# Gate weight sums of the second layer divided between VectorE and GpSimd, with the steps around them reordered

**Profile.** How to read it: one execution, slowest core, us unless ns; L and a number is a source line. 1 busy time by engine, 2 the same in 40 slices (tenths; PEclk the granted TensorE clock), 3 DMA queues, 4 the chain that set the end, 5 groups by cost and what they waited for, 6 DMA issues and landing times.

```text
span 1058.4 us, 12135 instructions
## 1 busy us (share of the span) xinstructions
PE 903.5 (85%) x4874; PEld 515.1 (49%) x4874; DVE 499.3 (47%) x781; ACT 258.4 (24%) x630; POOL 156.4 (15%) x107
## 2 busy tenths in 40 slices
PE   8999999999999999999989999954574846665677
PEld 6665645668888857545444463422131413131232
DVE  6899899836622445689795643210020202020121
ACT  4585978414421012402132120000000000000000
POOL 0887686830000000000000000000000000000000
PEclk9999999999999999999999999977797888787898
DMA  9444243252247353525229849999999999999998
GB/s 372 193 159 159 80 159 150 95 195 91 80 183 291 148 199 123 193 82 224 92 82 379 344 181 430 428 440 436 428 432 429 436 436 433 431 436 432 434 417 337
DMA packets 20629, 292.97 MB, mean 277 GB/s; under 512 B 6624, under 2 KB 7648, under 8 KB 9952
## 3 DMA queue, kind: packets, MB, share of 16 engines
q1 hardware_dynamic: 20432, 292.23, 67.2%
q10 hardware_dynamic: 144, 0.00, 0.0%
HBM read 291.18 MB, written 1.05 MB: 276 GB/s over the span
## 4 chain that ended last, share of the span: by engine, by line
PE 57%; DMA 28%; DVE 8%; issue 2%; ACT 2%; POOL 2%; SPq 0%; DVEq 0%; POOLq 0%; ACTq 0%
DMA mem<-in_experts 27%; PE psum L343 8%; PE psum L334 7%; PE psum L1742 7%; PE psum L350 7%; PE psum L2160 6%; PE psum L2289 3%; PE psum L2314 3%; PE psum L1005 2%; PE psum L2143 1%; PE psum L1769 1%; PE psum L1759 1%; PE psum L1800 1%; DVE mem L2422 1%; PE psum L1774 1%
## 5 line engine op out<-in xcount | busy, mean ns | idle before, releaser
L1742 PE MATMUL psum<-mem 128*32 128x512 f32 x1016 | 137.3, 691 | 70.8 <-DMA mem<-in_experts 70.8
L334 PE MATMUL psum<-mem,hT 128*128 128x512 f32 x288 | 126.3, 594 | 0.0
L1742 PEld LDWEIGHTS psum<-mem 128*32 128x32 f32 x1016 | 34.9, 124 | 159.4 <-issue 81.5
L334 PEld LDWEIGHTS psum<-mem,hT 128*128 128x128 f32 x288 | 55.7, 196 | 63.6 <-issue 63.5
L1908 DVE SCALAR_TENSOR_TENSOR mem<-mem,psum 128x512 f32<-128x512 f32 x8 | 5.5, 689 | 163.6 <-ACT mem L1624 163.6
L1769 PE MATMUL psum<-mem 128*32 128x512 f32 x244 | 38.0, 755 | 46.4 <-DMA mem<-in_experts 45.0
L350 PE MATMUL psum<-hT,mem 128*128 128x256 f32 x256 | 57.6, 382 | 0.0
L1622 ACT ACTIVATE mem<-psum 128x256 f32<-128x256 f32 x8 | 3.1, 384 | 220.1 <-PE psum L1750 220.1
L343 PE MATMUL psum<-hT,mem 128*128 128x256 f32 x256 | 56.7, 380 | 0.0
L343 PEld LDWEIGHTS psum<-hT,mem 128*128 128x128 f32 x256 | 48.2, 190 | 8.0 <-issue 1.5
L350 PEld LDWEIGHTS psum<-hT,mem 128*128 128x128 f32 x256 | 48.0, 190 | 7.0
(11 more groups left out here) (425 smaller groups left out, 1508.5 us busy)
## 6 DMA issues: line engine op xcount, KB each, us to landing
mem<-in_front SPq DMA_DIRECT2D x37, 2048.0 KB, 8.4
mem<-in_experts SPq DMA_DIRECT2D x14, 2048.0 KB, 12.4
mem<-in_experts SPq DMA_DIRECT2D x7, 4096.0 KB, 22.8
mem<-in_wo_units SPq DMA_DIRECT2D x2, 2048.0 KB, 15.1
mem<-in_experts SPq DMA_DIRECT2D x4, 1024.0 KB, 10.0
mem<-in_experts SPq DMA_DIRECT2D x3, 512.0 KB, 28.6
con<-in_constants SPq DMA_DIRECT2D x1, 1035.0 KB, 18.0
xn<-in_first SPq DMA_DIRECT2D x2, 512.0 KB, 5.8
```

Of the source, the lines that this page charges most:

```text
L334: ins = pe.matmul(dst, tokens[:, k, i], w[:, k, :], start=(k == 0), stop=(k == KD - 1))
L1742: ins = pe.matmul(banks[m // 2 % 2][32 * q:32 * q + 32, :], xgT[:, k, 32 * q:32 * q + 32], w[q][:, FF * kk:FF * kk + FF], start=(k == 0), ...
```

**Starting point.**

| what | value |
|---|---|
| time, median of 3 runs | 1060.22 us (1059.4 to 1062.74) |
| profiled execution, time | 1060.22 us |
| profiled execution, span | 1058.4 us |
| PE busy | 903.5 us, 85% |
| DVE busy | 499.3 us, 47% |
| ACT busy | 258.4 us, 24% |
| POOL busy | 156.4 us, 15%, all in the first quarter of the span |
| chain that ended last | PE 57%, DMA 28%, DVE 8% |

**Task.**

```python
h = rms_norm_2(x, norm_mix[l])
proj = h @ w_in[l]
hq, hf, hi, hog, dq, dk, dv, gate_hg, gate_da = jnp.split(proj, splits, axis=-1)
...
o_hg = hgrn2_chunked(heads_hg(hq), heads_hg(1.0 - f), heads_hg(hi), heads_hg(jnp.log(f)))
o_hg = rms_norm_2(o_hg, hg_out_norm[l]) * jax.nn.silu(heads_hg(hog))
y_hg = o_hg.reshape(B, S, HG_WIDTH) @ w_branch_hg[l]
...
o_da = diff_attention(qn[..., 0, :], qn[..., 1, :], kn[..., 0, :], kn[..., 1, :], v, lam)
o_da = rms_norm_2(o_da, da_out_norm[l]) * (1.0 - lam_init)
y_da = o_da.reshape(B, S, DA_WIDTH) @ w_branch_da[l]
mixed = jax.nn.sigmoid(gate_hg) * y_hg + jax.nn.sigmoid(gate_da) * y_da
x = x + mixed @ w_out[l]
x = x + hier_moe(rms_norm_2(x, norm_moe[l]), ...)   # 32 experts, the weights of all are read
```

**Modification.** Of the four sums of each gate, VectorE keeps one (`gate_sum2`); GpSimd makes the other three, ordered by `c_step` and `quarter_sums`. VectorE's sum of gate 0 now stands before the first mask, and that of gate 1 after piece 3. The norm of the recurrent branch (`norm_sums`, its root on ScalarE, `norm_out`, the product with `og`) moves one to two pieces earlier, and so does the turning of `og` on TensorE (from piece 5 to piece 4). The loads of `gda1` and `bda` wait for GpSimd's last sum in place of VectorE's. In the output product, two sums on VectorE move forward: `SUMS_M1` stands before the three `add_product(0, ...)`, and `SUMS_W1` before `weigh_da(3)`.

```diff
...
                 elif FRONT[n][0] == "gda1":
-                    sp.wait_ge(quarter_sums.sem, SUMS_GATE + 4)
+                    sp.wait_ge(c_step.sem, C_STEPS + 3)
                 elif FRONT[n][0] == "bda":
-                    sp.wait_ge(quarter_sums.sem, SUMS_GATE + 8)
+                    sp.wait_ge(c_step.sem, C_STEPS + 6)
                 load_unit(sp, n)
...
             gpsimd_of_first_layer(pool)
+            assert c_step.made == C_STEPS
+            for g, (left, right, first, _) in enumerate(GATES):
+                b11, b21, b12, b22 = gate_quarters(g)
+                unit_ready(pool, right)
+                link(pool, pool.tensor_tensor(b12, b12, b22, ALU.add), c_step)
+                pool.wait_ge(quarter_sums.sem, GATE_SUMS[g])
+                if g == 1:
+                    pj.to_read(pool, PJ_GHG + 3)
+                link(pool, pool.tensor_tensor(gate_sum1, gate_sum2, b22, ALU.subtract), c_step)
+                unit_ready(pool, left)
+                if g == 1:
+                    pj.to_read(pool, PJ_GHG + 6)
+                for a in range(2):
+                    ins = pool.tensor_tensor(gate_sum4[:, a], gate_sum2[:, 2 * a:2 * a + 2], b21[:, 2 * a:2 * a + 2], ALU.add)
+                link(pool, ins, c_step)
...
                     gate_of_first_quarter(0)
-                elif a == 3:
+                elif a == 2:
                     act.wait_ge(oss_ready, 1)
                     act.activation(ors, oss, ACT.Sqrt, scale=1.0 / P, bias=eps).then_inc(ors_ready, 1)
+                elif a == 3:
                     gate_of_quarter(0, 4, 3)
...
                     act.wait_ge(da_full, a - 1)
-                if a == 5:
+                if a == 4:
                     evacuate_turned(hgT_, TP_HG, 2, scale=0.5)
...
                         elif n == 1:
-                            pe.wait_ge(quarter_sums.sem, SUMS_GATE + 4 * g + 2)
+                            pe.wait_ge(quarter_sums.sem, GATE_SUMS[g])
                         elif n == 3:
-                            pe.wait_ge(quarter_sums.sem, SUMS_GATE + 4 * g + 3)
+                            pe.wait_ge(c_step.sem, C_STEPS + 3 * g + 2)
                         elif n == 4:
                             unit_ready(pe, GATES[g][1])
+                            pe.wait_ge(c_step.sem, C_STEPS + 3 * g + 1)
                         elif n == 6:
-                            pe.wait_ge(quarter_sums.sem, SUMS_GATE + 4 * g + 4)
+                            pe.wait_ge(c_step.sem, C_STEPS + 3 * g + 3)
                         pj.to_fill(pe, s)
...
                 gate_products(range(7 * a + 4, 7 * a + 7))
-                if a == 5:
+                if a == 4:
                     pe.wait_ge(og_ready, 1)
...
                 link(dve, dve.tensor_tensor(dst, dst, src, ALU.mult), prod_ready)
-            def gate_sum(g, n):
-                b11, b21, b12, b22 = gate_quarters(g)
-                if n == 1:
-                    unit_ready(dve, GATES[g][1])
-                    ins = dve.tensor_tensor(b12, b12, b22, ALU.add)
-                elif n == 2:
-                    unit_ready(dve, GATES[g][0])
-                    if g == 1:
-                        pj.to_read(dve, PJ_GHG + 1)
-                    ins = dve.tensor_tensor(gate_sum2, b11, b12, ALU.add)
-                elif n == 3:
-                    if g == 1:
-                        pj.to_read(dve, PJ_GHG + 3)
-                    ins = dve.tensor_tensor(gate_sum1, gate_sum2, b22, ALU.subtract)
-                else:
-                    if g == 1:
-                        pj.to_read(dve, PJ_GHG + 6)
-                    s2, s21 = (b.rearrange("p (a k) n -> p a k n", a=2) for b in (gate_sum2, b21))
-                    for a in range(2):
-                        ins = dve.tensor_tensor(gate_sum4[:, a], s2[:, a], s21[:, a], ALU.add)
-                link(dve, ins, quarter_sums)
-                assert quarter_sums.made == SUMS_GATE + 4 * g + n
-
             for i in range(2):
                 s = PJ_HOG + i
-                if i == 1:
-                    gate_sum(0, 1)
                 dve.wait_ge(th_hog, i + 1)
...
                 pj.emptied(dve.tensor_copy(o_hg[:, i, :], pj.tile(s)[:, :]), s)
-                if i == 0:
-                    gate_sum(0, 2)
             for i in range(2):
...
                 tp.emptied(dve.tensor_copy(oda[:, q, P * h:P * h + P], da_outputs(a)), da_turned(a))
+
+            def gate_sum(g):
+                b11, b21, b12, b22 = gate_quarters(g)
+                unit_ready(dve, GATES[g][0])
+                dve.wait_ge(c_step.sem, C_STEPS + 3 * g + 1)
+                if g == 1:
+                    dve.wait_ge(c_step.sem, C_STEPS + 3)
+                    pj.to_read(dve, PJ_GHG + 1)
+                link(dve, dve.tensor_tensor(gate_sum2, b11, b12, ALU.add), quarter_sums)
+                assert quarter_sums.made == GATE_SUMS[g]
...
             pieces = da_pieces()
+            gate_sum(0)
             da_mask(*pieces[0])
...
                     take_gate(1, 1)
-                    gate_sum(1, 3)
                 elif a == 6:
...
                 if a == 0:
-                    gate_sum(0, 3)
-                elif a == 1:
-                    gate_sum(0, 4)
+                    norm_sums(o_, oss_ready)
                 elif a == 2:
                     take_gate(0, 4)
-                    norm_sums(o_, oss_ready)
+                    link(dve, norm_out(o_, ors_ready, hgain), dve2)
                 elif a == 3:
-                    gate_sum(1, 1)
-                    gate_sum(1, 2)
-                elif a == 4:
-                    link(dve, norm_out(o_, ors_ready, hgain), dve2)
                     dve.tensor_tensor(og_, og_, o_, ALU.mult).then_inc(og_ready, 1)
-                elif a == 5:
-                    gate_sum(1, 4)
+                    gate_sum(1)
                 elif a == 6:
...
             form(m_sum2_, m_diff3_, a22, ALU.add, SUMS_M2)
+            form(m_diff1_, a21, a22, ALU.subtract, SUMS_M1)
             x11, x12, x21, x22 = (xres[:, i, 512 * c:512 * c + 512] for i in range(2) for c in range(2))
...
             add_product(0, x21, 0.5)
+            form(b11, w_sum2, b22, ALU.subtract, SUMS_W1)
             weigh_da(3)
-            form(m_diff1_, a21, a22, ALU.subtract, SUMS_M1)
-            form(b11, w_sum2, b22, ALU.subtract, SUMS_W1)
             add_product(1, x21, -0.5)
...
```

More of the change, by code:

```diff
@@ L1383, in build @@
             int(n) for n in TP_END1 + np.cumsum([0, 2, 2, 2, 1, 10, 2, 4, 4]))
-        TP_HG = TP_DA + 5
+        TP_HG = TP_DA + 4
         def da_turned(a):
-            return TP_DA + (a + 2 if a >= 5 else a)
+            return TP_DA + (a + 2 if a >= 4 else a)
         def da_outputs(a):
@@ L1456, in build @@
         m_diff3_, m_diff4_, m_sum2_, m_diff1_ = (thda_[:, 512 * n:512 * n + 512].rearrange("p (k t) -> p k t", k=4) for n in range(4))
-        SUMS_GATE = 16
-        SUMS_W3, SUMS_M3, SUMS_W2, SUMS_M2, SUMS_M1, SUMS_W1, SUMS_M4, SUMS_W4 = (SUMS_GATE + 8 + n for n in range(1, 9))
+        GATE_SUMS = (17, 18)
+        SUMS_W3, SUMS_M3, SUMS_W2, SUMS_M2, SUMS_M1, SUMS_W1, SUMS_M4, SUMS_W4 = (18 + n for n in range(1, 9))
+        C_STEPS = 6
         GATES = (("ghg0", "ghg1", PJ_GHG, thhg_), ("gda0", "gda1", PJ_GDA, thda_))
```

**Forecast.** The prediction took TensorE's own work to bound the kernel from 507 to 632 us, then continuous loading for the experts. Its terms, -2.9 + 2.8 + 0.5 = +0.4 us, gave 1060.6 us, range 1057.0 to 1064.3.

**After the run.** Run time went up by 1.8%.

The changed kernel takes 1080.67 us (median of 4 runs, 1079.85 to 1081.03), the kernel before 1061.13 us on the same chip: a ratio of 1.0183, 95% interval 1.0164 to 1.0203. It is 19.5 us slower, far outside the range of the prediction. The span of the profiled execution is 1077.8 us (1058.4 before).

A forecast was written before the change was run, and what follows sets the result against it.

The forecast's parts named there:

- What bounds the stage, and what a microsecond is worth there: From 507 to 632 us the chain is TensorE's own work; each microsecond it idles there is one at the end.
- The stall of 2.91 us goes away, 2.9 us are given back: Before gate 1's fourth product, TensorE's 2.91 us wait for VectorE's sum L2526 disappears, giving back about 2.9 us.
- A GpSimd sum of 2048 columns takes 4 to 6 us by estimate: In the gate stage, estimated from GpSimd's 1.91 to 3.15 us for 1024 columns.
- Gate 1's moved sum, done by 545 us, would be in time for TensorE: GpSimd starts it after gate 1's second sum near 539 us, ends by 545; TensorE wants it near 549.
- The sums W1 and M1 of the output product, moved ahead of `weigh_da(3)`, cost 2.8 us: W1 (2.29 us) and M1 (about 0.69 us) push back `weigh_da(3)`, and TensorE's second output product, by about 2.8 us.
- 0.5 us of new waiting early in the gates: VectorE's first mask stands behind a 2.29 us sum, norm sums precede piece 1's combining; 0.5 us allowed.
- the way to the slower side: GpSimd and VectorE slow each other, first pieces slip 2 to 3 us, gate 1's sum late: 1064.5 us; slower 0.22.

**Why the prediction was wrong.**

The forecast was 1060.6 us; the kernel took 1080.7 us.

**The main cause.** Sums on GpSimd hold up VectorE, and VectorE is what TensorE waits for in the gate stage, where the gates' products and the attention run. A VectorE scaling of two numbers per partition, 0.17 us long by itself, lasted 3.66 us beside a GpSimd sum of 4.51 us and ended 0.02 us behind it; seven such holds took 20.6 us where these instructions need 2.6 us. That stage takes 14.8 us more: 10.0 us of added waits and 4.9 us, by estimate nearly all of lower clock behind the waits. With GpSimd's sums cut from one instruction of 2048 columns into four of 512, same work and same order, the kernel took 1065.4 us where it took 1076.2 us uncut (the output product's two sums put back in both); with GpSimd sums on spare memory added to the kernel before, that one went from 1062.5 to 1074.5 us. The kernel with sums on spare memory keeps the old order and uses no result of GpSimd in the gates, so neither the new order nor late results of GpSimd can be the main cause.

**Step by step.**

- *What bounds the stage, and what a microsecond is worth there:* right in the price: TensorE's added 19.44 us reached the start of the experts one for one, and the tail was not shortened by it. The reading that the chain there is TensorE's own work throughout was too coarse: from 533.57 to 551.94 us it ran through VectorE (below).
- *The stall of 2.91 us goes away, 2.9 us are given back:* the stall went, but the gain did not come, as new waits took its place. With only the norm moved, and all sums left on VectorE, it did not come either: three small waits took the place of one (2.99 us in place of 3.31 us) and the time stayed within 0.2% of the kernel before.
- *A GpSimd sum of 2048 columns takes 4 to 6 us by estimate:* right, 4.5 us. *Gate 1's moved sum, done by 545 us, would be in time for TensorE:* in time, but not at that hour. GpSimd made it from 551.4 to 555.9 us, and TensorE, late itself, came for it at 568 us; no wait of TensorE was released by GpSimd.
- *The sums W1 and M1 of the output product, moved ahead of `weigh_da(3)`, cost 2.8 us:* right in mechanism, too small in price. The wait grew by 2.90 us, and the product after it took 5.37 us in place of 3.67 us at a granted clock of 0.68: 4.6 us in all. With the two sums put back, the wait and the product had their old lengths and the time was 1076.2 us.
- *0.5 us of new waiting early in the gates:* this step failed. It priced what moved within VectorE's order and took VectorE and GpSimd for independent. That they slow each other stood only as the way to the slower side, at 1064.5 us, just outside the prediction's own range; the gate stage lost 14.8 us.

**Much of this could have been read from the profile before.** The chain that ended last went through VectorE ahead of the stall, one instruction behind the other, so what held VectorE up there had little slack to vanish in:

```profile
533.57 0.53 DVE mem L2622
...
535.30 2.30 DVE mem L2517
...
549.60 2.30 DVE mem L2526
551.94 1.98 PE psum L2289 x4
```

And in the first layer GpSimd works beside VectorE, and the timeline there shows the holding. GpSimd, kernel before:

```profile
57.36 1.27 POOL L651 TENSOR_TENSOR mem<-mem 128x512 f32<-128x512 f32 x1
58.71 2.06 POOL L652 TENSOR_TENSOR mem<-mem 128x512 f32<-128x512 f32 x1
```

VectorE, kernel before, with GpSimd at work beside it and, from 70.44 to 72.81 us, idle:

```profile
56.99 0.68 DVE L1159 TENSOR_TENSOR mem<-psum,mem 128x512 f32<-128x512 f32 x1
57.59 4.27 DVE L1166 TENSOR_TENSOR_SCAN mem<-mem 128x512 f32<-128x512 f32 x2
...
70.34 2.33 DVE L1166 TENSOR_TENSOR_SCAN mem<-mem 128x512 f32<-128x512 f32 x2
```

Two scans take 4.27 us beside GpSimd and 2.33 us without it, while L1159, which has one operand in PSUM and runs over the start of the same GpSimd instruction, keeps its 0.68 us. GpSimd's own sums of 1024 columns there took from 1.91 us, with VectorE idle, to 3.15 us, the first 1.01 us of it beside a VectorE scan already under way: GpSimd is held in its turn. The prediction took this spread for a price, and for a hint of mutual slowing only on its way to the slower side. The Trainium skill, page "SBUF — State Buffer", section "Who interferes with whom", has the rule: a VectorE instruction with two SBUF inputs, or in a 2-port mode as `tensor_scalar` can be, and a GpSimd instruction that reads SBUF exclude each other, the first keeps the port for its whole instruction and "the other fully blocks". The trace agrees: in the changed kernel six short VectorE instructions that met a GpSimd sum ended 0.02 to 0.16 us behind the GpSimd instruction that they met, and one of 1.23 us by itself ended 1.08 us behind.

**What to carry to other kernels.**

Moving work from VectorE to GpSimd is not taking it away from VectorE: a GpSimd instruction that reads SBUF can stop VectorE for as long as it lasts, so price it at up to the longest GpSimd instruction (here 4.5 us) on each VectorE instruction of the chain that it can meet, unless that is of a kind not held here (one operand in PSUM, a reduction, a reciprocal). If the work must go there, cut it into short instructions: quarters took back 10.8 of the 13.7 us that the kernel with whole sums lost to the kernel before, and even so it stayed slower by a ratio of 1.0023 (1.0006 to 1.0040). Putting it where VectorE's chain has slack is the other way to try; no run here did. And before moving an instruction ahead of the one that another engine waits for, look whether it ran for nothing where it stood.

**What the runs showed of the hardware.**

- A VectorE scaling of 128x2 elements took 3.66 us in place of 0.17 us, and a `tensor_tensor` of 128x1 took 3.71 us in place of 0.16 us, beside a GpSimd sum. A reduction and reciprocals in the same stretches kept their times (0.42 and 0.17 to 0.20 us).
- A wait of TensorE can cost more than its length. After waits of 5.56 and 3.83 us the granted clock was 0.59 over the next 7.4 us and 0.68 over the next 5.4 us. The length of the wait alone does not decide it: in the kernel before with only the norm moved, a wait of 1.92 us before the output product's second product was followed by the same 5.37 us, while a wait of 2.91 us in the gates of the kernel before left the four records after it at 1.98 us (1.88 us undisturbed).
